# State-space decay matrices: where the running sums are spread and where the exponents are formed

### What does this kernel compute?

```python
def ssd_chunked(x, dt, a, bm, cm, s0):
    # h_t = exp(dt_t a) h_{t-1} + dt_t x_t B_t^T ; y_t = h_t C_t  (grouped B/C)
...
    a_cs = jnp.cumsum((dt * a).reshape(B, n, L, G, J), axis=2).transpose(0, 1, 3, 4, 2)
...
    causal = jnp.tril(jnp.ones((L, L), dtype=bool))
    seg = a_cs[..., :, None] - a_cs[..., None, :]
    decay = jnp.exp(jnp.where(causal, seg, -jnp.inf))
    cb = jnp.einsum('bclgn,bcsgn->bcgls', cm, bm)
    y_diag = jnp.einsum('bcgls,bcgjls,bcsgjp->bclgjp', cb, decay, xdt)
    decay_to_end = jnp.exp(a_cs[..., -1:] - a_cs)
    states = jnp.einsum('bcsgn,bcgjs,bcsgjp->bcgjpn', bm, decay_to_end, xdt)
...
    y_off = jnp.einsum('bclgn,bcgjpn,bcgjl->bclgjp', cm, s_prev, jnp.exp(a_cs))
    y = (y_diag + y_off).reshape(B, T, H, P)
```

### What was edited?

The row products, the bfloat16 splits, the selector and their transposes are gone. The running sums are transposed once (as before for the exponentials), copied out of PSUM and written to DRAM (`sum_rows`); for each unit n a transfer on the sync engine's queue (`spread_row`, placed between the strips by `heads_behind`) reads one 512-long row and writes it to all 128 partitions of `mm`, 256 KB. ScalarE then forms max(0, own sum - row sum) with a Relu, four instructions of 128 columns a unit (`below`), two units ahead of the Exp, which takes exp of the negative. The Relu makes every exponent non-positive; what the causal mask shuts comes out finite and is set to zero by CB, of which there are now two copies, each masked for one direction. Six buffers `mm` rotate in place of four, so unit n waits for the y_part that read unit n-6. Of a group's 16 products with CB, VectorE takes six (direction 0 heads 4 and 6, direction 1 heads 0, 2, 4 and 6) and GpSimd ten. Some constants and semaphores of the load at the start go or are renamed with it.

```diff
...
@@ -156,8 +153,8 @@
         tmpd = [alloc(TT, 2 * SH) for _ in range(2)]
-        acs3 = alloc(TL * 2 * 3 * SH // 2).bitcast(BF16).rearrange("p (t d s h) -> p t d s h", t=TL, d=2, s=3)
-        rowsT = alloc(2 * T // 2).bitcast(BF16).rearrange("p (d t) -> p d t", d=2)
+        spread_mem = top[0] - 2 * TT * 2 * SH
+        alloc(3 * T - 2 * TT * 2 * SH)
         RAW = C + T + 8
@@ -174,10 +171,10 @@
         cb_mem = top[0]
-        cb = alloc(TL, P)
-        NM = 4
-        mm = [alloc(TL, P) for _ in range(NM)]
-        row_exps = mm[NM - 1].rearrange("p t l -> p (t l)")[0:2 * SH, :]
+        cb = [alloc(TL, P), view(spread_mem + 2 * T, (TL, P))]
+        mm = [alloc(TL, P) for _ in range(4)] + [view(spread_mem + i * T, (TL, P)) for i in range(2)]
+        NM = len(mm)
+        row_sums, row_exps = [mm[i].rearrange("p t l -> p (t l)")[0:2 * SH, :] for i in (2, 3)]
         S = [alloc(GW) for _ in range(2)]
...
@@ -339,6 +334,7 @@
         decay_rows = nc.dram_tensor("decay_rows", [2 * SH, T], F32).ap()
+        sum_rows = nc.dram_tensor("sum_rows", [2 * SH, T], F32).ap()

...
@@ -408,6 +405,29 @@
             strips[-1][1] = key
+
+        def heads_behind(lo, hi):
+
+            head_rows.setdefault(len(strips) - 1, []).extend(range(lo, hi))
+
+        def head_of(n):
+
+            return n // (2 * HPG), n // HPG % 2, n % HPG
+
+        def by_vector(n):
+
+            _, d, h = head_of(n)
+            return h % 2 == 0 and (d == 1 or h >= HPG // 2)
+
+        def masked(n):
+
+            mine = sum(by_vector(i) == by_vector(n) for i in range(n + 1))
+            return S_("M_ready_dve" if by_vector(n) else "M_ready"), mine
+
+        def M_over(n):
+
+            before, o = divmod(n // 2, HPG)
+            return is_full(("y", before)) if o == HPG - 1 else (S_("M_used"), before * (HPG - 1) + o + 1)

...
@@ -733,15 +753,8 @@

-                pe.wait_ge(S_("acs_out"), 2)
-                key = ("acsT", 0)
-                ps = open_(pe, key).bitcast(BF16)
-                for d in range(2):
-                    for t in range(TL):
-                        ins = nc.tensor.transpose(ps[0:3 * SH, d * T + t * P:d * T + (t + 1) * P],
-                                                  acs3[:, t, d, :, :].rearrange("p s h -> p (s h)"), identb)
-                ins.then_inc(is_full(key)[0], 1)
-                key = ("acsT", 1)
+                pe.wait_ge(S_("acs_out"), 1)
+                key = ("acsT",)
                 ps = open_(pe, key)
@@ -753,6 +766,8 @@
                 slot = full_strip(pe, w_in, X0 + g * GW)
+                if g:
+                    heads_behind(2 * g * HPG - 2, 2 * g * HPG)
                 for m in range(4):
@@ -779,6 +794,7 @@
                 slot = full_strip(pe, w_in, Z0 + g * GW)
+                heads_behind(2 * g * HPG, 2 * g * HPG + NM)
                 z_name = "z%d" % g
@@ -791,14 +807,6 @@
                 pe.wait_ge(*is_free(("Btok", g, 1)))
-
-                def rows_of(d, h):
-                    key = ("R", g, d, h)
-                    ps = open_(pe, key, 1, 0, 2)
-                    hh = g * HPG + h
-                    pe.wait_ge(*is_free(("acsT", 0)))
-                    mmul(ps[:, :], selb[0:3 * SH, hh:hh + 1].to_broadcast([3 * SH, P]),
-                         rowsT[0:3 * SH, d, :], start=True, stop=True).then_inc(is_full(key)[0], 1)

@@ -828,12 +836,8 @@

-                rows_of(0, 0)
-                rows_of(0, 1)
                 z_part(2)
                 first_state(0, 5, 8)
-                rows_of(0, 2)
-                rows_of(0, 3)
                 for i in range(2, 6):
@@ -847,7 +851,8 @@
                     pe.wait_ge(S_("xdt_ready"), (g * 2 + d) * 4 + b + 1)
-                    pe.wait_ge(S_("M_ready"), n + 2)
+                    pe.wait_ge(*masked(n))
+                    pe.wait_ge(*masked(n + 1))
                     for c in range(TL):
@@ -858,10 +863,6 @@

-                def rows_on(p):
-                    for h in range(2):
-                        rows_of(p // 4, p % 4 * 2 + h)
-
                 for b in range(HPG // 2):
@@ -870,15 +871,10 @@
                     y_part(0, b)
-                    if b < 3:
-                        rows_on(b + 2)
-                rows_of(1, 2)
                 next_part(g + 1, 0)
-                rows_of(1, 3)
+                heads_behind(2 * g * HPG + NM, 2 * g * HPG + 14)
                 for b in range(HPG // 2):
                     y_part(1, b)
-                    if b < 2:
-                        rows_on(b + 6)
                     for i in range(2 * b + 1, min(2 * b + 3, 7)):
@@ -898,6 +894,7 @@
             slot = full_strip(pe, w_in, GC0 + 512)
+            heads_behind(2 * SG * HPG - 2, 2 * SG * HPG)
             seven_begin("gc1", slot, of_hT, hT_sums, hT_ready, side_sums, banks=(0, 7))
@@ -1335,6 +1332,19 @@
             sp.dma_start(col, a["cols"]).then_inc(S_("cols_in"), 16)
+
+            def spread_row(n):
+
+                if n == 0:
+                    sp.wait_ge(S_("steps_ready"), 1)
+                    sp.wait_ge(S_("decay_rows_out"), 32)
+                if n >= NM:
+                    sp.wait_ge(*M_over(n - NM))
+                g, d, h = head_of(n)
+                r = d * SH + g * HPG + h
+                sp.dma_start(mm[n % NM].rearrange("p t l -> p (t l)"), sum_rows[r:r + 1, :].to_broadcast([P, T]))\
+                    .then_inc(S_("block%d_in" % (n % NM)), 16)
+
             for n, (pieces, _, slot) in enumerate(strips):
@@ -1344,6 +1354,8 @@
                     sp.dma_start(row, a["rows"]).then_inc(S_("rows_in"), 16)
+                for i in head_rows.get(n, ()):
+                    spread_row(i)

...
@@ -1556,13 +1567,11 @@
                         if g == 0:
-                            act.wait_ge(*is_full(("acsT", 0)))
-                            ps = bank(("acsT", 0)).bitcast(BF16)
-                            run(rowsT[0:3 * SH, :, :], ps[0:3 * SH, :].rearrange("p (d t) -> p d t", d=2), ACT.Copy)\
-                                .then_inc(is_free(("acsT", 0))[0], 1)
-                            act.wait_ge(*is_full(("acsT", 1)))
-                            run(row_exps, bank(("acsT", 1))[0:2 * SH, :], ACT.Exp).then_inc(is_free(("acsT", 1))[0], 1)
-                            act.wait_ge(*is_free(("acsT", 1)))
+                            act.wait_ge(*is_full(("acsT",)))
+                            run(row_sums, bank(("acsT",))[0:2 * SH, :], ACT.Copy)
+                            run(row_exps, bank(("acsT",))[0:2 * SH, :], ACT.Exp).then_inc(is_free(("acsT",))[0], 1)
+                            act.wait_ge(*is_free(("acsT",)))
+                            act.dma_start(sum_rows, row_sums).then_inc(S_("decay_rows_out"), 16)
                             act.dma_start(decay_rows, row_exps).then_inc(S_("decay_rows_out"), 16)
@@ -1587,14 +1596,26 @@
                 if g == 0:
-                    act.wait_ge(S_("decay_rows_out"), 16)
+                    act.wait_ge(S_("decay_rows_out"), 32)
                     spread(0, 0)
                 spread(g, 1)
+                def below(n):
+
+                    _, d, h = head_of(n)
+                    at = d * SH + g * HPG + h
+                    act.wait_ge(S_("block%d_in" % (n % NM)), 16 * (n // NM + 2))
+                    for c in range(TL):
+                        ins = run(mm[n % NM][:, c, :], mm[n % NM][:, c, :], ACT.Relu, scale=-1.0, bias=acs[:, TC + c, at:at + 1])
+                    ins.then_inc(S_("below_made"), 1)
+
                 for d in range(2):
                     for h in range(HPG):
                         n = (g * 2 + d) * HPG + h
-                        act.wait_ge(*is_free(("R", g, d, h)))
-                        run(mm[n % NM], mm[n % NM], ACT.Exp).then_inc(S_("decay_ready"), 1)
+                        if h % 2 == 0:
+                            below(n)
+                            below(n + 1)
+                        act.wait_ge(S_("below_made"), n + 1)
+                        run(mm[n % NM], mm[n % NM], ACT.Exp, scale=-1.0).then_inc(S_("decay_ready"), 1)
                         if d and g < SG - 1 and h == 3:
...
@@ -2086,19 +2107,6 @@
             v.tensor_tensor(wend, tmpd[1], acs, ALU.subtract).then_inc(S_("acs_out"), 1)
-            lat = acs[:, TC:TT, :].rearrange("p t (d h) -> p t d h", d=2)
-            r4 = res.rearrange("p t (d h) -> p t d h", d=2)
-
-            dve.wait_ge(S_("consts_in"), 16 * 3)
-            for d in range(2):
-                v.tensor_scalar(shut[d], mask[d], -1.0, 1e30, ALU.add, ALU.mult)
-            step(v.tensor_copy(identb, ident))
-            step(v.tensor_copy(selb[0:3 * SH, :], self_[0:3 * SH, :]))
-            step(v.tensor_copy(acs3[:, :, :, 0, :], lat))
-            step(v.tensor_tensor(r4, lat, acs3[:, :, :, 0, :], ALU.subtract))
-            step(v.tensor_copy(acs3[:, :, :, 1, :], r4))
-            step(v.tensor_tensor(r4, r4, acs3[:, :, :, 1, :], ALU.subtract))
```

(78 more changed lines are left out.)

### Where does the old version spend its time?

How to read it: one execution, slowest core, us unless ns; L and a number is a source line. 1 busy time by engine, 2 the same in 40 slices (tenths; PEclk the granted TensorE clock), 3 DMA queues, 4 the chain that set the end, 5 groups by cost and what they waited for, 6 DMA issues and landing times.

```text
span 1617.5 us, 25586 instructions
## 1 busy us (share of the span) xinstructions
PE 1522.1 (94%) x9970; PEld 1046.3 (65%) x9971; DVE 897.1 (55%) x1520; ACT 383.7 (24%) x692; POOL 312.1 (19%) x315
## 2 busy tenths in 40 slices
PE   5999999999999999999999999999999989999792
PEld 2567567567567788888755558888775665555451
DVE  2557848758758889762277766564262223333224
ACT  4442432432432410001133325101101201111012
POOL 0206516416417500000000000000000032222122
PEclk9999999999999999999999999999999979999996
DMA  9803401401411467221101002132546379999994
GB/s 341 328 22 72 129 15 40 130 24 29 130 40 39 157 238 256 79 100 58 53 1 52 18 35 104 53 123 105 190 175 243 103 251 394 393 396 327 396 340 169
DMA packets 110349, 248.61 MB, mean 154 GB/s; under 512 B 5665, under 2 KB 15142, under 8 KB 110274
## 3 DMA queue, kind: packets, MB, share of 16 engines
q1 hardware_dynamic: 86800, 180.60, 31.0%
q0 software_dynamic: 14288, 48.96, 8.5%
q10 hardware_dynamic: 9186, 18.01, 4.1%
HBM read 225.40 MB, written 22.15 MB: 153 GB/s over the span
## 4 chain that ended last, share of the span: by engine, by line
PE 79%; DVE 12%; DMA 5%; issue 2%; ACT 1%; POOL 0%; ACTq 0%; DVEq 0%; POOLq 0%
PE psum L581 26%; PE psum L1276 9%; PE psum L513 9%; PE psum L1295 4%; PE psum L517 3%; PE psum L527 3%; DMA arena<-exp_w_d 3%; PE psum L694 2%; PE psum L1089 2%; PE psum L971 2%; PE psum L828 1%; DVE arena L2383 1%; PE psum L819 1%; PE psum L853 1%; DVE arena L2161 1%
## 5 line engine op out<-in xcount | busy, mean ns | idle before, releaser
L581 PE MATMUL psum<-arena 128*128 128x256 f32 x2128 | 472.4, 380 | 5.5 <-DVE arena L2051 2.1
L581 PEld LDWEIGHTS psum<-arena 128*128 128x128 f32 x2128 | 400.3, 190 | 73.1 <-issue 18.0
L1276 PE MATMUL psum<-arena 128*32 128x256 f32 x2816 | 169.4, 393 | 16.3 <-DMA arena<-exp_w_d 11.3
L1276 PEld LDWEIGHTS psum<-arena 128*32 128x32 f32 x2816 | 96.8, 112 | 82.0 <-issue 26.1
L513 PE MATMUL psum<-arena 128*128 128x512 f32 x320 | 140.4, 593 | 0.0
L513 PEld LDWEIGHTS psum<-arena 128*128 128x128 f32 x320 | 59.3, 189 | 69.5 <-issue 69.2
L1979 DVE SCALAR_TENSOR_TENSOR arena<-arena 128x772 f32<-128x772 f32 (+1 forms) x96 | 101.9, 1062 | 3.4
L2761 DVE TENSOR_TENSOR arena<-arena,psum 128x128 f32<-128x128 f32 x44 | 12.8, 290 | 154.4 <-ACT arena L1823 154.4
L2877 POOL TENSOR_TENSOR arena<-arena 128x512 f32<-128x512 f32 x64 | 90.8, 1425 | 16.0 <-ACT arena L1597 15.9
L2912 POOL IOTA arena<- 128x4 int32 x1 | 0.1, 131 | 448.3 <-DVEq L476 448.3
L2938 POOL DMA_DIRECT2D slots<-arena x92 | 50.0, 545 | 188.0 <-DVE arena L2771 167.5
(11 more groups left out here) (400 smaller groups left out, 2168.6 us busy)
## 6 DMA issues: line engine op xcount, KB each, us to landing
arena<-exp_w_d SPq DMA_DIRECT2D x48, 2048.0 KB, 19.3
arena<-w_in_d SPq DMA_DIRECT2D x22, 2048.0 KB, 7.9
arena<-ada_w_d POOLq DMA_DIRECT2D x8, 2048.0 KB, 8.9
slots<-arena POOLq DMA_DIRECT2D x1, 9216.0 KB, 27.3
arena<-ada_w_d SPq DMA_DIRECT2D x4, 2048.0 KB, 20.6
arena<-decay_rows ACTq DMA_DIRECT2D x16, 512.0 KB, 6.7
arena<-ssd_proj_d SPq DMA_DIRECT2D x4, 2048.0 KB, 8.0
slots<-arena POOLq DMA_DIRECT2D x92, 64.0 KB, 5.0
```

The source lines that it names most:

```text
L581: ins = mmul(bank((name, at))[:, i * 256:(i + 1) * 256], held[:, k, i * P:(i + 1) * P], passed[:, k, :], start=(p in (1, 5, 6) and i == 0 ...
L1276: ins = mmul(psU[q * R:(q + 1) * R, 0:2 * HF].rearrange("r (w j c) -> r w j c", w=2, c=R), XT[:, k % 2, k // 2, :], by_q[:, :, k, :, q, :] ...
```

### What were the times without the change?

| what | us |
|---|---|
| median of 3 runs | 1627.46 (1624.63 to 1628.18) |
| the profiled execution, span | 1617.5 |
| PE (TensorE matmul) busy | 1522.1 (94%) |
| DVE (VectorE) busy | 897.1 (55%) |
| ACT (ScalarE) busy | 383.7 (24%) |
| POOL (GpSimd) busy | 312.1 (19%) |

### Did it help?

New time over old: 1.012, so slower.

The changed kernel is slower: 1644.82 us median (1643.09 to 1648.01) against 1626.05 (1622.56 to 1628.18), a ratio of 1.012 with a 95% interval of 1.0103 to 1.0138. The forecast was 1612 us.

A forecast was written before the change was run, and what follows sets the result against it. TensorE, nearly without a gap between 128 and 560 us, was taken as the bound. The terms -14 - 1 - 4 - 4.6 + 6 gave about -17 us, shaded to -15, so 1612 us, range 1601 to 1628.

The forecast's parts named there:

- the new waits: TensorE's added waits in the four groups, mainly direction 1's first y_part and the last pair's rows: 6 us in all.
- every landing at 4 to 5 us: Row transfers into a freed buffer: each lands some 4 to 5 us later, estimated from 6.7 us for 512 KB.
- strongest way to the other side: Direction 1: buffer-to-product loop exceeds TensorE's pace, 2.5 us per y_part, 40 against 23 saved, about 1644 us; slower had 0.10.
- The price of its work: ScalarE's Relus and Exps: 1.75 us a unit, 3.5 a pair, against about 4.5 us between y_parts on TensorE.
- 1 to 3 were forecast: Direction 1's first y_part, behind ScalarE's gate Silu in the middle of each group: a wait of 1 to 3 us.
- 64 row products at 0.22 us: TensorE's queue: each removed row product costs 0.22 us of issue, so 64 of them save 14 us.
- The relief of VectorE: VectorE loses 256 exponent instructions, so TensorE's 6.6 us of waits for its state outputs fall by say 4 us.
- the 17 of the sum: Whole kernel: -14 - 1 - 4 - 4.6 + 6, about -17 us, before shading to -15.
- The terms of 1 us for the transposes: TensorE at the start: removing the bfloat16 transposes saves about 1 us.

### Why was the prediction wrong?

The main cause of the measured outcome is that, in three of the four groups, the rows of the group's last two units land late. (A row is one head's 512 running sums, 256 KB once it is spread to 128 partitions; a unit is one head in one direction, and each `y_part` on TensorE needs two of them.) The change sends these rows when two other large transfers are under way: the 2 MB weight strip, issued 2.9 us earlier on the same queue, and 1 MB of exponentials for the next group, issued on ScalarE's queue within 0.4 us of them. They landed after 13.2 us, ScalarE stood idle for 8.45, and TensorE for 6.38, 6.93 and 6.43 us at three group ends. With the exponentials issued four Exps later and nothing else changed, the rows landed after 6.4 to 6.8 us, the waits fell to 0.17 to 0.25, and the kernel took 1621.14 us, 0.9968 of the kernel before, instead of 1644.82, 1.012 of it. That one collision therefore costs about 24 us, more than the whole loss of 18.8.

The step that failed is the size of the new waits. The prediction put 6 us on all four groups. It named the right place, since it expected the last pair's rows to share the queue with a 2 MB strip, but it priced every landing at 4 to 5 us, from the 6.7 us of 512 KB transfers, which at the group ends of the kernel before met no strip. The median landing of all 64 rows was indeed 4.4 us; the total was set by the six that met 3 MB of other traffic. (Eighteen more, issued right behind a later strip, took 8.6 to 10.7 us, but ScalarE needed them only some 40 us later.) It also left the 1 MB on the other queue out of the reckoning, and the strip's new place in time. The rows wait in the sync engine's queue for free buffers, and the strip behind them with them: at the end of group 0 it was issued at 171.43 us in place of 164.1, so that it no longer landed before the exponentials were issued. No run gave the strip its old place back, so what that alone would save is not shown.

That the two queues share their means was shown twice: the strip took 14.9 us in place of 7.9, and only 10.0 with the exponentials moved; and moving only ScalarE's transfers halved the landing of the sync engine's rows. The Trainium skill, "DMA: Bandwidth & Descriptors", section "Issuing engines are not separate DMA queues", says that transfers started by different engines run on the same 16 DMA engines and interleave; these runs agree. Megabytes alone do not measure that traffic. In the kernel before, between 260 and 310 us, the 1.05 MB on ScalarE's queue took 10.2% of the DMA engines' time and the 2.10 MB on the sync engine's queue 12.3%: per byte the exponentials, which are spread from few rows, cost 1.7 times the strip.

Order within the queue matters too, but less. With the last rows issued ahead of the strip the kernel took 1626.6 us, 18 less than the changed kernel; the last wait was still 2.25 us in group 1, with the rows beside the exponentials and the strip right behind. That either cure removes most of the wait fits a landing set by the sum of what is in flight.

A second cost was not in the sum at all: behind each long idle time the granted clock was below 1.00 (in group 1, 0.78 over 8 us and 0.83 over the next 10), that is, at 1.2 in place of 2.4 GHz for part of the time. The last `y_part` took 1.97 us in place of 1.10 and the next 32 projections 15.46, 14.91 and 14.80 in place of 14.00: (3 x 0.87) + 3.2 = 5.8 us over three group ends, on top of 19.7 us of idle. The Trainium skill, "TensorE: Matmul & The Clock Gate", section "What's actually happening", describes these two levels and the fall after idle time; the trace agrees, and waits of 1.83 us left the clock at 1.00. Between these lengths one wait alone does not tell: behind 2.69 us in the last group the 16 matmuls took 1.10 us in the changed kernel and 1.98 in the one with the exponentials moved.

The prediction's strongest way to the other side gave the measured time, 1644 us, but by luck: it had a wait of 2.5 us in every `y_part` of direction 1, because ScalarE and the transfers in series could not keep up. The trace shows two of the four without a wait. With three of four Relus left out the kernel still took 1633.77 us and still waited 5.43 us at the end of group 1, so ScalarE is a secondary cost. The price of its work was about right: eight Relus and two Exps take 3.5 us a pair, as forecast, and direction 1's first `y_part` waited 1.83 us in three groups and 2.69 in the last, behind the gate's Silu, where 1 to 3 were forecast. These waits are 8.2 us in sum, so they alone were more than the 6 us allowed.

The gain was over-priced as well. The prediction took 64 row products at 0.22 us, 14 us, as leaving the time whole, because TensorE works nearly without a gap there (it was busy 96% of 128 to 560 us). In the kernel before, with those products cut to two columns and all else kept, the time fell by only 4.9 us (0.998, interval 0.9968 to 0.9993). A group of 120.17 us became 1.1 shorter: its sixteen products gave back about 2.3 us, not 3.5, and 1.2 of that returned as waits for VectorE and GpSimd. Those waits had been short, under 1 us each in that group, because the row products filled time in which TensorE would have waited; a queue that looks full can be paced by its neighbours. The relief of VectorE did come: TensorE's two largest waits for its state outputs, 6.6 us before, are 2.7 after, about the 4 us forecast. With the collision removed the changed kernel is 3 to 7 us faster than the one before, not the 17 of the sum (its terms add to 17.6). Put 4.9 for the 14 us, and for the 6 us the 8.8 that TensorE waited for masked products with the exponentials moved, and the sum comes to -5.7 us where -5.6 was measured. The terms of 1 us for the transposes and 4 us for VectorE were not timed alone, so this is agreement of a sum and no proof of each term.

### What carries over to other kernels?

When work moves from an engine into transfers, write down for each transfer what else is in flight when it is issued, on every queue, and price the landing of the worst one, since a single late one a round sets the time. A transfer that waits for a buffer also holds back everything behind it in its queue, so ask where the others move to. Then look for traffic with slack: here 1 MB for the next group, moved by four Exps, was worth 24 us. And before counting an instruction on a nearly full engine as time to be won, ask which waits it hides; shrinking it while keeping its waits measures that directly.

### What did the runs show of the hardware?

VectorE's elementwise product of 128 x 512 float32 in SBUF took 0.69 us with GpSimd idle, and up to 1.42 us with GpSimd running beside it. In group 1 of the changed kernel the one at 290.38 overlaps a GpSimd instruction (289.69 to 291.24), the one at 295.51 none. VectorE's and then GpSimd's timeline:

```profile
290.38 1.42 DVE L2191 TENSOR_TENSOR arena<-arena 128x512 f32<-128x512 f32 x1
...
295.51 0.69 DVE L2191 TENSOR_TENSOR arena<-arena 128x512 f32<-128x512 f32 x1
```

```profile
289.69 1.55 POOL L2861 TENSOR_TENSOR arena<-arena 128x512 f32<-128x512 f32 x1 [0.36 <-DVE arena L2183]
```

The same holds the other way: that GpSimd instruction took 1.55 us there, where the median of its 24 was 1.04. Not every overlap slows both: a VectorE instruction of the same shape ran from 289.65, beside the same GpSimd instruction, and took 0.69 us. What moves from one of these two engines to the other is therefore not priced by its time alone. Also, a 256 KB row spread to 128 partitions landed within 3.1 us at best and 13.4 at worst in one execution.
